# Folding the modulation's scale into the input projection's weights, and its shift into a bias row

## The edit

The norm's output is no longer modulated: the transposed, normalised x itself is split, the low part by VectorE. The blocks of x are loaded ahead of most of `w_ada`, and the first two tiles of projection weights ahead of its last half. In `project_in` ScalarE scales each 128-row slice of the weights by the column `scale` as it takes the high part, and VectorE does so for the low part, in eight instructions each instead of one. GpSimd multiplies each slice with `shift` and adds the eight up; TensorE sums that over partitions with a column or matrix of minus ones, in the middle of the same job, and the evacuation adds the result. The bias rows of the gates are loaded after the norm.

```diff
     def split_high(self, act, n):
-        act.wait_ge(self.full_ready, n + 1)
-        self.nc.scalar.activation(self.columns(self.hi, n), self.full[:, n % 2], ACT.Copy).then_inc(self.hi_ready, 1)
+        act.wait_ge(self.turned_ready, n + 1)
+        self.nc.scalar.activation(self.columns(self.hi, n), self.turned[:, n % 2], ACT.Copy).then_inc(self.hi_ready, 1)
...
-    def modulate(self, dve, n):
...
-    def split_low(self, pool, n):
-        pool.wait_ge(self.hi_ready, n + 1)
-        self.nc.gpsimd.tensor_tensor(self.columns(self.lo, n), self.full[:, n % 2],
+    def split_low(self, dve, n):
+        dve.wait_ge(self.hi_ready, n + 1)
+        self.nc.vector.tensor_tensor(self.columns(self.lo, n), self.turned[:, n % 2],
                                      self.columns(self.hi, n).bitcast(F32), ALU.subtract).then_inc(self.lo_ready, 1)
...
+                for n in range(1, 4):
+                    norm.load(sp, n)
+                load_half(0)
+                for n in range(4, NT):
+                    norm.load(sp, n)
                 load_half(1)
                 load_half(2)
-                norm.load(sp, 0)
+                w_in.load(sp, 0)
+                w_in.load(sp, 1)
                 load_half(3)
-                for n in range(1, NT):
-                    norm.load(sp, n)
...
+                pe.wait_ge(const_in, 16 * len(constants))
+                for n in range(NT - 3):
+                    norm.turn(pe, n)
                 pe.wait_ge(c_ready, 1)
-                for i in range(4):
+                multiply(0)
+                for n in range(NT - 3, NT):
+                    norm.turn(pe, n)
+                for i in range(1, 4):
                     multiply(i)
...
-                for i in range(3):
-                    take(i)
                 norm.normalise(dve, 0)
                 norm.normalise(dve, 1)
-                take(3)
                 for n in range(NT):
-                    norm.modulate(dve, n)
+                    norm.split_low(dve, n)
                     if n + 2 < NT:
                         norm.normalise(dve, n + 2)
+                dve.wait_ge(small_in, 32)
+                dve.wait_ge(const_in, 16 * len(constants))
+                for i in range(4):
+                    take(i)
...
-                    nc.scalar.activation(whi[:, n % 2, 0:KD * wide], raw[:, n % 2, 0:KD * wide],
-                                         ACT.Copy).then_inc(hi_ready, 1)
+                    for kk in range(KD):
+                        at = slice(kk * wide, (kk + 1) * wide)
+                        last = nc.scalar.activation(whi[:, n % 2, at], raw[:, n % 2, at], ACT.Copy,
+                                                    scale=k.scale[:, 0, kk:kk + 1])
+                    last.then_inc(hi_ready, 1)
...
+            @block.gpsimd
+            def _(pool):
+                s = Steps(pool, pool_vec)
+                for n, (kind, j, wide) in enumerate(jobs):
+                    pool.wait_ge(w_arrived[n % 2], 16 * (n // 2 + 1))
+                    if n:
+                        pool.wait_ge(shifted_ready, n)
+                    if n >= 2:
+                        pool.wait_ge(bias_ready, n - 1)
+                    if kind == "tm" and j == 0:
+                        pool.wait_ge(row_ready, len(late))
+                    for kk in range(KD):
+                        w, by = raw[:, n % 2, kk * wide:(kk + 1) * wide], k.shift[:, 0, kk:kk + 1]
+                        if kk == 0:
+                            nc.gpsimd.tensor_scalar(shifted(n), w, by, None, ALU.mult)
+                            continue
+                        s.link(nc.gpsimd.tensor_scalar(term(n), w, by, None, ALU.mult))
+                        last = nc.gpsimd.tensor_tensor(shifted(n), shifted(n), term(n), ALU.add)
+                        if kk < KD - 1:
+                            s.link(last)
+                    last.then_inc(shifted_ready, 1)
...
-                    nc.vector.tensor_tensor(wlo[:, 0:KD * wide], raw[:, n % 2, 0:KD * wide],
-                                            whi[:, n % 2, 0:KD * wide].bitcast(F32), ALU.subtract).then_inc(lo_ready, 1)
+                    for kk in range(KD):
+                        at = slice(kk * wide, (kk + 1) * wide)
+                        last = nc.vector.scalar_tensor_tensor(wlo[:, at], raw[:, n % 2, at], k.scale[:, 0, kk:kk + 1],
+                                                              whi[:, n % 2, at].bitcast(F32), ALU.mult, ALU.subtract)
+                    last.then_inc(lo_ready, 1)
...
+                def shift_product(n):
+                    pe.wait_ge(shifted_ready, n + 1)
+                    if n:
+                        pe.wait_ge(evacuated, n)
+                    if jobs[n][0] == "tm":
+                        nc.tensor.matmul(out[:, (n + 1) % 2, 0:TMW], k.neg_ones[:], shifted(n),
+                                         start=True, stop=True).then_inc(bias_ready, 1)
+                    else:
+                        nc.tensor.matmul(out[0:jobs[n][2], (n + 1) % 2, 0:1], shifted(n), k.neg_ones[:, 0:1],
+                                         start=True, stop=True).then_inc(bias_ready, 1)
...
                     pe.wait_ge(hi_ready, n + 1)
+                    if n:
+                        pe.wait_ge(bias_taken, n)
...
+                            if t == NT // 2:
+                                shift_product(n)
```

More of the change, by code:

```diff
@@ L113, in __init__ @@
         self.xn = sb(tag + "xn", [P, 2, D])
-        self.full = sb(tag + "full", [P, 2, KD, P])
         self.turned = ps(tag + "turned", [P, 2, KD, P])
         self.x_in = [sem(tag + f"x_in{b}") for b in range(4)]
-        (self.ssq_ready, self.std_ready, self.rstd_ready, self.normed, self.turned_ready, self.full_ready,
+        (self.ssq_ready, self.std_ready, self.rstd_ready, self.normed, self.turned_ready,
          self.hi_ready, self.lo_ready, self.eps_ready) = map(
-            sem, [tag + n for n in ("ssq_ready", "std_ready", "rstd_ready", "normed", "turned_ready", "full_ready",
+            sem, [tag + n for n in ("ssq_ready", "std_ready", "rstd_ready", "normed", "turned_ready",
                                     "hi_ready", "lo_ready", "eps_ready")])
@@ L175, in turn @@
         if n >= 2:
-            pe.wait_ge(self.full_ready, n - 1)
+            pe.wait_ge(self.lo_ready, n - 1)
         for j in range(KD):
@@ L189, in on_scalar, with __init__, load, adaln_and_norm @@
             self.split_high(act, n)
[L191 to L206, removed]
+class InWeights:
+    def __init__(self, nc, ctx, d, raw):
+        sem = allocators(nc, ctx)[2]
+        self.d, self.raw, self.arrived = d, raw, [sem("w_in_arrived0"), sem("w_in_arrived1")]
+        self.jobs = [("lr", 0, RANK)] + [("fm", j, P) for j in range(NFM)] + [("tm", j, TMW) for j in range(NTM)]
+    def load(self, sp, n):
+        kind, j, wide = self.jobs[n]
+        src = self.d["w_in_lr"] if kind == "lr" else self.d["w_in_fm" if kind == "fm" else "w_in_tm"][j]
+        sp.dma_start(self.raw[:, n % 2, 0:KD * wide], src).then_inc(self.arrived[n % 2], 16)
+def adaln_and_norm(nc, k, d, constants, hi, lo, w_in):
     with ExitStack() as ctx:
@@ L222, in adaln_and_norm @@
         row = ps("mod_row", [P, BUF, HALF])
-        w_in = [sem(f"ada_w_in{b}") for b in range(BUF)]
+        ada_in = [[sem(f"ada_w_in{b}_{h}") for h in range(2)] for b in range(BUF)]
         const_in, c_in, small_in, c_sig_ready, c_ready, row_ready, row_taken, vec = map(sem, (
@@ L228, in adaln_and_norm @@
         halves = [(m, h) for m in (1, 0) for h in range(2)]
+        PIECES = [[(0, KD)]] * 3 + [[(0, HJ), (HJ, KD)]]
         with nc.Block() as block:
@@ L235, in load_half @@
                     src = d["w_ada"][:, m * D + h * HALF:m * D + (h + 1) * HALF].rearrange("(k p) n -> p k n", p=P)
-                    sp.dma_start(w[:, i % BUF], src).then_inc(w_in[i % BUF], 16)
+                    for piece, (x, y) in enumerate(PIECES[i]):
+                        sp.dma_start(w[:, i, x:y], src[:, x:y]).then_inc(ada_in[i][piece], 16)
                 sp.dma_start(c_raw[:], d["c_col"]).then_inc(c_in, 16)
-                load_half(0)
+                norm.load(sp, 0)
                 for dst, name in constants:
@@ L243, in _ @@
                     sp.dma_start(dst[:], d[name]).then_inc(small_in, 16)
-                for which, dst in enumerate((k.gate1, k.gate2)):
-                    sp.dma_start(dst[:], d["b_gate_rep"][:, which]).then_inc(small_in, 16)
+                for n in range(1, 4):
[3 more added lines that the diff above has]
+                    norm.load(sp, n)
                 load_half(1)
                 load_half(2)
-                norm.load(sp, 0)
+                w_in.load(sp, 0)
+                w_in.load(sp, 1)
                 load_half(3)
-                for n in range(1, NT):
-                    norm.load(sp, n)
             @block.scalar
@@ L257, in _ @@
                 norm.on_scalar(act)
-            @block.gpsimd
-            def _(pool):
```

(81 more changed lines are left out.)

## The program it belongs to

```python
c_act = jax.nn.silu(c)
mod = (c_act @ w_ada[l] + b_ada[l])[:, None, :]
shift1, scale1, gate1, shift2, scale2, gate2 = jnp.split(mod, 6, axis=-1)
h = rms_norm(x, g_norm_mix[l]) * (1.0 + scale1) + shift1
proj = h @ w_in          # IN_W columns: queries, keys, values, gates, and 16 of a gate's rank
```

## The kernel as it stood

| what | value |
|---|---|
| time, median of 3 runs | 3946.73 us (3944.23 to 3947.88) |
| the profiled execution, its time | 3934.88 us |
| the profiled execution, its span | 3933.1 us |
| TensorE busy, 40 to 60 us | 10.13 us of 20 |
| VectorE busy, 40 to 60 us | 19.71 us of 20 |
| GpSimd busy, 40 to 60 us | 10.46 us of 20 |
| transfers, 40 to 60 us | 55 GB/s |
| TensorE busy, 80 to 100 us | 20.00 us of 20 |
| TensorE busy, 200 to 300 us | 97.46 us of 100 |

### One profiled run, no edit

The page is one execution under the profiler, slowest core; times in us unless marked ns, Lnnn a source line. Parts: engine busy times, 40 slices in busy tenths (PEclk is TensorE's granted clock), DMA queues, the critical chain, the costliest instruction groups (busy, mean ns, idle before and its releaser), DMA issues. The chain is left out here.

```text
span 3933.1 us, 46621 instructions
## 1 busy us (share of the span) xinstructions
PE 3163.8 (80%) x13920; PEld 2485.7 (63%) x13920; DVE 2351.5 (60%) x4992; ACT 1532.9 (39%) x2186; POOL 1730.0 (44%) x1714
## 2 busy tenths in 40 slices
PE   6999799894947649467394889988998988898886
PEld 3897567682825537356273677777776776676775
DVE  4523555351724427346361478787777887887878
ACT  2200443220202102012021366666666666666655
POOL 1002351206154262441624366665665666566653
PEclk8998899896968769688696999999999999999998
DMA  6513321231312113122131577777777777777776
GB/s 213 177 44 153 128 97 70 81 119 43 113 43 72 62 45 107 51 64 67 43 131 62 211 259 251 266 263 258 259 261 249 262 259 263 256 260 260 251 251 240
DMA packets 242837, 645.57 MB, mean 164 GB/s; under 512 B 54688, under 2 KB 55984, under 8 KB 240816
## 3 DMA queue, kind: packets, MB, share of 16 engines
q1 hardware_dynamic: 135088, 371.12, 26.4%
q0 software_dynamic: 107648, 273.25, 20.8%
HBM read 568.46 MB, written 75.76 MB: 164 GB/s over the span
## 5 line engine op out<-in xcount | busy, mean ns | idle before, releaser
L2110 ACT ACTIVATE ex_prod<-ex_ring,ex_present 128x512 f32<-128x512 f32 x1024 | 692.8, 685 | 486.0 <-DVE total L2193 321.9
L2029 POOL DMA_INDIRECT ex_ring<-peer_v_dram,sp_row x512 | 536.2, 1047 | 500.6 <-ACT ex_prod L2110 389.6
L1666 POOL DMA_INDIRECT gate_scratch<-ro_dense_gate,ro_dense_place x512 | 500.0, 977 | 452.0 <-DVE ro_dense_gate L1823 296.8
L2193 DVE TENSOR_TENSOR total<-total,ex_prod 128x512 f32<-128x512 f32 x1016 | 671.0, 682 | 22.2 <-issue 14.0
L1496 PE MATMUL ra_dots<-h_hi_a,px_uhi 128*128 128x512 f32 x1024 | 421.6, 412 | 228.1 <-issue 117.7
L2024 POOL DMA_INDIRECT ex_pick<-act_scratch,sp_place x512 | 494.4, 966 | 244.8 <-issue 157.3
L1485 DVE SCALAR_TENSOR_TENSOR px_ulo<-px_uhi,px_u 128x512 fp32r<-128x512 f32 x256 | 170.7, 710 | 630.5 <-ACT px_uhi L1478 501.7
L1508 ACT ACTIVATE ra_act<-ra_dots 128x512 f32<-128x512 f32 x128 | 76.5, 598 | 1010.5 <-remote 539.1
L1496 PE MATMUL ra_dots<-h_lo_a,px_uhi 128*128 128x512 f32 x1024 | 417.5, 408 | 62.9 <-issue 62.9
L2069 PE MATMUL ex_y<-ex_vhi,ex_whi 128*128 128x512 f32 x768 | 324.5, 423 | 151.3 <-DVE total L2162 124.6
L1500 PE MATMUL ra_dots<-h_hi_a,px_ulo 128*128 128x512 f32 x1024 | 287.4, 409 | 169.0 <-issue 153.4
(11 more groups left out here) (286 smaller groups left out, 5630.7 us busy)
## 6 DMA issues: line engine op xcount, KB each, us to landing
px_u<-peer_u_dram SPq DMA_DIRECT2D x256, 512.0 KB
px_v<-peer_v_dram SPq DMA_DIRECT2D x128, 512.0 KB
gate_scratch<-clear_zeros SPq DMA_DIRECT2D x16, 2048.0 KB, 18.8
act_scratch<-ra_act SPq DMA_DIRECT2D x128, 256.0 KB
ex_g<-gate_scratch SPq DMA_DIRECT2D x128, 256.0 KB
w_in_raw<-w_ada_dram SPq DMA_DIRECT2D x64, 256.0 KB, 3.8
w_ada_half<-w_ada_dram SPq DMA_DIRECT2D x4, 2048.0 KB, 13.9
ro_raw<-w_peer_q_dram SPq DMA_DIRECT2D x8, 1024.0 KB, 4.9
```

The costliest lines, as they stand in the source:

```text
L1666: nc.gpsimd.indirect_dma_start(elements, bass.IndirectOffsetOnAxis(ap=places[:, i:i + 1], axis=0), dense_gate[:, t, q:q + 1], None).then_i ...
L2029: nc.gpsimd.indirect_dma_start(ring[:, i], None, rows, bass.IndirectOffsetOnAxis(ap=which[:, RING * s + i:RING * s + i + 1], axis=0)).then ...
L2110: nc.scalar.activation(prod[:, h], ring[:, i, h * HALF:(h + 1) * HALF], ACT.Copy, scale=present[:, b, i:i + 1]).then_inc(prod_ready, 1)
L2193: nc.vector.tensor_tensor(total[:, t, at], total[:, t, at], prod[:, h], ALU.add).then_inc(row_added, 1)
```

## On the chip

Change in run time: +0.36%.

The kernel became slower: 3958.27 us (median of 22 runs, 3945.2 to 3972.79) against 3944.45 us for the kernel before in 22 runs on the same chip, a ratio of 1.0036 with a 95% interval of 1.0024 to 1.0048. The profiled execution of after took 3958.45 us, its span is 3956.7 us.

What follows compares the result with a forecast made beforehand. Arrival of 13.6 MB was to bound the early stretch, then TensorE, continuously busy in the projection: 22 us earlier start less 9 us given back, net 13 to 14 us, so 3933 us, range 3925 to 3942.

Steps and rivals of the forecast that it cites:

- 22 us won ahead of the projection: Before the projection: modulation and split of x move under the transfers, so it starts near 51 us instead of 73.30 us.
- 9 us given back in it: On TensorE's path in the projection: 6 us for sixteen shift products and 3 us for low splits in eight instructions.
- The low split of the wide jobs: In the projection's wide jobs: 2293 ns in one instruction becomes eight, 0.5 us more in each of seven, 3 us.
- the early stretch: Ahead of the projection: 13.6 MB arrive in 43 us at 316 GB/s; block ends near 48 us, projection starts near 51 us.
- The shift products: On TensorE in the projection: sixteen, about 0.5 us each for 256 columns and 0.25 us for one column, 6 us in all.
- TensorE was not to wait for GpSimd: In the projection: GpSimd's fifteen operations cost at most 722 ns each, 11 us, and are asked for a job later; no wait.
- The forecast's path to a slower kernel: GpSimd's fifteen steps take twice that beside VectorE; TensorE waits about 2 us in sixteen jobs, 32 us, near 3965 us; slower: 0.05.

## Looking back

### Why the prediction was wrong

The forecast was 3933 us, 13 to 14 us faster, from 22 us won ahead of the projection and 9 us given back in it. Measured: 13.8 us slower (ratio 1.0036, interval 1.0024 to 1.0048). The main cause is that in each of the seven wide jobs of the projection TensorE now stands still for about 3 us (1.5 us in the last) until VectorE has made the low part of the weights, 20.0 us in all against 4.2 us before, and that its granted clock falls to half for 3.4 to 6.8 us in four of the jobs. With nothing changed but TensorE's order in those jobs, three token tiles' high products ahead of the low ones, the waits vanish, the clock stays at 1.00, the last evacuation of the projection starts 29.7 us earlier, and the kernel takes 0.9969 of the time of the kernel before (0.9949 to 0.9988).

Point by point:

- *The low split of the wide jobs was put at 0.5 us more each, 3 us in all.* This is the step that failed worst. The split went from 2.29 us to 4.7 us: about 1 us for eight instructions that scale as well, in place of one that does not (3.26 us with GpSimd doing one eighth of its work), and about 1.4 us for GpSimd at work beside them. The forecast took TensorE as busy without a pause in the projection, but it had only 16 high matmuls, 1.9 us, to cover the split; the 2.29 us of before already made it wait 0.6 us per job, so nearly every added microsecond fell on the path. Cost: 20.0 - 4.2 = 15.8 us of waits, and with the clock of the next point 24.0 us where 3 us were put down. The next largest miss is the early stretch, 14.5 us.
- *The clock was not in the sum.* Less its wait, a wide job takes 26.93 - 3.23 = 23.7 us where the clock stays at 1.00 (2.4 GHz). The four jobs with a stretch at the lower level (1.2 GHz) take 29.35, 28.13, 28.06 and 29.24 us with waits of 2.93 to 2.94 us, so 26.4, 25.2, 25.1 and 26.3 us without them: 2.7 + 1.5 + 1.4 + 2.6 = 8.2 us more. With GpSimd left with one eighth of its work, and waits of 1.5 us, the clock stays at 1.00 through all seven jobs, and so it does without waits. Why it fell behind some waits of about 3 us and not behind others stays open.
- *The early stretch was to end when 13.6 MB have arrived, and the projection to start near 51 us, 22 us sooner.* It starts at 65.80 us, 7.5 us sooner. The transfers are done before 40 us, and TensorE computes to 60.1 us: its four modulation products take about 7 us or more each at 512 columns in full precision, about 30 us in a row in the kernel before, where they began at 9.24 us. The change puts five transposed blocks ahead of them, and the first begins at 24.32 us. The trace of the kernel before had that price (30.56 us for 64 records), and it was left out of the sum. With the first product moved ahead of the fifth block, the second ahead of the seventh, the projection started at 56.25 us with the same transfers.
- *The shift products were put at 6 us, and that was nearly right: about 4.8 us.* The nine narrow jobs took 114.25 us (65.80 to 180.05 us) instead of 111.33 us (73.30 to 184.63 us), 2.9 us more. Of these some 1.2 us are clock: the first job begins at the lower level in both kernels, but stays there for 5.6 us instead of 3.2 us. That leaves 1.7 us for nine products. With the low split as one instruction, a wide job takes 24.3 us against 23.83 us at the same wait of 0.6 us, so some 0.45 us for each of seven, 3.1 us.
- *TensorE was not to wait for GpSimd, at 722 ns for each step.* It never does wait for it directly, though a step took more: 966 ns for a product and 763 ns for a sum. The harm came by another way, through VectorE's instructions beside it. The forecast's path to a slower kernel, to which it gave a chance of 0.05, had TensorE waiting for GpSimd's own chain.

Together: -7.5 us at the start, +2.9 us in the narrow jobs, +27.0 us in the wide ones (167.4 to 194.4 us; of these 15.8 waits, 8.2 clock and 3.1 shift products, which add up to within 0.1 us): 22.4 us at the projection's end. The time of the kernel moved by 13.8 us (0.36%, 0.24 to 0.48%) on one chip and by 0.48% (0.22 to 0.73%), 19 us, on another; the stages behind the projection vary by some 20 us between executions, and whether they give back a part is open.

### What to carry to other kernels

When a copy that feeds a matmul chain is cut into pieces, compare its new length with the work that TensorE has in hand until it asks for the result; a margin that is already overrun passes on every added microsecond, and a wait can cost more again in granted clock. Widening that margin by reordering the matmuls, here from 16 to 48, was worth 29.7 us without touching the slow copy. Before work is moved under transfers, add up what each engine has to do in the stretch, TensorE's full-precision products too: the transfers were done 20 us before TensorE was.

### What the runs showed of the hardware that was not expected

GpSimd at work beside VectorE lengthened short VectorE instructions much more than a long one: eight of 256 columns went from 3.26 us to 4.7 us, single ones up to 964 ns against 485 ns at most; one of 2048 columns went from 2.29 us to a median of 2.35 us. Who began first decided who was held up. A short instruction that began during one of GpSimd's sums ended 0.28 us behind that sum; a sum of GpSimd that began during the long instruction took 2.20 to 2.81 us instead of 0.74 us and ended some 0.6 us behind it. The accumulations of 512 columns kept their median of 752 ns with GpSimd beside them; GpSimd's products of 128 columns, 0.60 us at the shortest, took 0.92 to 1.15 us when they began during one. The Trainium skill (SBUF — State Buffer, "Who interferes with whom") has the issue order decide who is held up, which fits these. GpSimd's products by a column held VectorE only for a part of their length: of 34 short instructions that began during one, 18 ended 0.17 us ahead of its end, at most 0.2 us longer than alone, and 16 were not lengthened.

TensorE's granted clock fell from 2.4 to 1.2 GHz for 3.4 to 6.8 us in four of the six wide jobs in which the engine stood still once for about 3 us or more, each fall beginning within 0.9 us of the end of the stop. The two longest of these stops, 3.56 and 3.23 us, were followed by no fall; in a second execution, on another chip, there was a fall at the stops of these two jobs as well, five in all. With stops of 1.5 us per job, or none, no fall was seen in the wide jobs.
